# The second half of a prompt in three column tiles in place of two

## The edit

The tiles of half B become 344, 344 and 336 columns wide. Every unit that goes by tile (feed-forward, norms, GLU, output projections) follows, so B has three where it had two, and `ORDER` is woven anew from them. The cross-attention's query projection still takes 512 columns, and so waits for the second tile (first 512 columns) and the third. What belongs to the end of the prompt, the last 30 columns of the GLU, moves to the third tile, and the input is loaded in three pieces.

```diff
-TILES = {"A": [(0, 352), (352, 352), (704, 384)], "B": [(0, 512), (512, 512)]}
+TILES = {"A": [(0, 352), (352, 352), (704, 384)], "B": [(0, 344), (344, 344), (688, 336)]}
...
-            pe.wait_ge(*T.at("h", ("C", l, X, {("A", 0): 1, ("A", 1): 2, ("B", 0): 0, ("B", 1): 1}[(X, tt)])))
+            pe.wait_ge(*T.at("h", ("C", l, X, {("A", 0): 1, ("A", 1): 2, ("B", 0): 1, ("B", 1): 2}[(X, tt)])))
...
-            if (X, t) == ("B", 1):
+            if (X, t) == ("B", 2):
                 if l:
                     dve.wait_ge(*T.at("u30b", (l - 1, cc)))
-                stt(out=self.vf(NM["u30"], 120)[:, cc * 30:(cc + 1) * 30], in0=th[:, 482:512], scalar=1.0, in1=pa[:, 482:512], op0=ALU.add,
+                stt(out=self.vf(NM["u30"], 120)[:, cc * 30:(cc + 1) * 30], in0=th[:, 306:336], scalar=1.0, in1=pa[:, 306:336], op0=ALU.add,
                     op1=ALU.mult).then_inc(*T.up("u30", (l, cc)))
...
-        for t in range(2):
+        for t in range(3):
             x0, w = self.xcols("B", t)
             eng.dma_start(out=self.xT[:, :, x0:x0 + w], in_=d["x"][:, :, x0:x0 + w]).then_inc(*T.up("xB%d" % t, 0, 16))
```

More of the change, by code:

```diff
@@ L1811, in G @@
                 sp.wait_ge(*T.at("cnst", ("n", l)))
-            if cc == 3 and (X, t) == ("B", 1):
+            if cc == 3 and (X, t) == ("B", 2):
                 sp.wait_ge(*T.at("u30b", (l, 3)))
```

## The program it belongs to

```python
def trunk_layer(x, ...):
    x = x + 0.5 * swiglu(rmsnorm(x, g_ffn1), w1a, w3a, w2a)          # d_ff 4096
    h = rmsnorm(x, g_mix)
    c_a, c_g, r_q, r_k, r_v, r_g = split(h @ w_in)                   # 6 x 512
    conv_out = conv_mixer(c_a, c_g, ...)      # GLU, causal conv of 31, LayerNorm, swish
    ret_out = retention_mixer(r_q, r_k, r_v, r_g, ...)   # rotary, chunks of 128, GroupNorm, gate
    x = x + concatenate([conv_out, ret_out]) @ w_out
    x = x + cross_attn(rmsnorm(x, g_ca), mem_k, mem_v, w_cq, w_co)   # 256 memory tokens
    x = x + 0.5 * swiglu(rmsnorm(x, g_ffn2), w1b, w3b, w2b)
    return x, ...

def swiglu(h, w1, w3, w2):
    return (silu(h @ w1) * (h @ w3)) @ w2
```

## Baseline

| | before |
|---|---|
| time, median of 3 runs (lowest) | 4401.66 us (4392.22) |
| profiled execution: time, span | 4401.96, 4400.4 us |
| TensorE matmul busy | 3930.2 us (89%), 23536 matmuls |
| VectorE busy | 2019.9 us (46%) |
| ScalarE busy | 1313.3 us (30%) |
| mean granted TensorE clock, slowest core | 0.954 |
| chain that ended last | TensorE 78%, DMA 6%, VectorE 6%, ScalarE 5% |
| of it w1/w3 and w2 matmuls (L676, L689) | 37% and 19% |

### Its profile

How to read it: one execution, slowest core, us unless ns; L and a number is a source line. 1 busy time by engine, 2 the same in 40 slices (tenths; PEclk the granted TensorE clock), 3 DMA queues, 4 the chain that set the end, 5 groups by cost and what they waited for, 6 DMA issues and landing times.

```text
span 4400.4 us, 65836 instructions; the slowest of 8 cores (4380.8 to 4400.4 us)
## 1 busy us (share of the span) xinstructions
PE 3930.2 (89%) x23536; PEld 2172.8 (49%) x23536; DVE 2019.9 (46%) x3976; ACT 1313.3 (30%) x2355; POOL 266.1 (6%) x498
## 2 busy tenths in 40 slices
PE   4899647878898999899999999879999999999998
PEld 2566323444454555555664445444444555564443
DVE  2444325444335445544444555454435555444444
ACT  2111313214533122332423232144432232452211
POOL 0000000000000000000000000000000000000000
PEclk8999878879999999999999999989999999999999
DMA  9586574583463434576655533843564326332543
GB/s 203 107 145 105 74 82 77 107 189 76 116 151 67 78 71 78 112 121 106 105 104 85 78 56 91 183 85 68 141 142 86 66 46 121 74 59 39 103 91 77
DMA packets 170392, 436.40 MB, mean 99 GB/s; under 512 B 82688, under 2 KB 93696, under 8 KB 150912
## 3 DMA queue, kind: packets, MB, share of 16 engines
q0 software_dynamic: 77984, 305.43, 41.8%
q1 hardware_dynamic: 92096, 126.76, 9.9%
HBM read 708.85 MB, written 74.31 MB: 178 GB/s over the span
## 4 chain that ended last, share of the span: by engine, by line
PE 78%; DMA 6%; DVE 6%; ACT 5%; issue 3%; SPq 2%; DVEq 0%; ACTq 0%
PE ps L676 37%; PE ps L689 19%; PE ps L900 5%; PE ps L748 5%; DMA Ud<-mt 3%; PE ps L925 3%; PE ps L737 2%; DMA mring<-Td 1%; ACT hM L1233 1%; ACT L1035 1%; DVE hF L1364 1%; DMA nmk<-mt 1%; PE ps L875 1%; SPq L1833 1%; DMA nrs<-mring 1%
## 5 line engine op out<-in xcount | busy, mean ns | idle before, releaser
L676 PE MATMUL ps<-hF,fring 128*128 128x352 bf16 (+2 forms) x10240 | 1915.9, 345 | 68.4 <-DVE xT L1374 42.2
L676 PEld LDWEIGHTS ps<-hF,fring 128*128 128x128 bf16 x10240 | 1001.1, 99 | 899.7 <-issue 116.6
L1391 DVE TENSOR_TENSOR gT<-sg,ps 128x512 bf16<-128x512 f32 (+2 forms) x640 | 378.8, 593 | 1526.9 <-PE ps L676 1167.6
L689 PE MATMUL ps<-gT,fring 128*128 128x512 bf16 (+2 forms) x5120 | 982.6, 349 | 75.7 <-DVE xT L1374 40.0
L1374 DVE SCALAR_TENSOR_TENSOR xT<-ps,xT 128x384 f32<-128x384 f32 (+2 forms) x1440 | 830.9, 595 | 366.2 <-PE ps L689 199.1
L1084 ACT ACTIVATE sg<-ps 128x512 f32<-128x512 f32 (+2 forms) x640 | 336.3, 528 | 1622.1 <-PE ps L676 1600.7
L689 PEld LDWEIGHTS ps<-gT,fring 128*128 128x128 bf16 x5120 | 504.4, 100 | 505.5 <-issue 114.8
L1035 ACT ACT_TABLE_LOAD x243 | 311.8, 1283 | 4.3
L748 PE MATMUL ps<-mring,hM 128*128 128x512 bf16 (+1 forms) x1088 | 255.5, 387 | 30.3 <-DVE mt L1560 29.7
L900 PE MATMUL ps<-hM,mring 128*128 128x352 bf16 (+2 forms) x1280 | 240.9, 348 | 13.8 <-ACT hM L1233 12.8
L900 PEld LDWEIGHTS ps<-hM,mring 128*128 128x128 bf16 x1280 | 127.2, 100 | 122.2 <-issue 17.1
(11 more groups left out here) (145 smaller groups left out, 2257.0 us busy)
## 6 DMA issues: line engine op xcount, KB each, us to landing
fring<-w1a POOLq DMA_DIRECT2D x64, 512.0 KB, 6.8
fring<-w3a POOLq DMA_DIRECT2D x64, 512.0 KB, 9.8
fring<-w2a POOLq DMA_DIRECT2D x64, 512.0 KB, 9.2
CKd<-ck POOLq DMA_DIRECT2D x32, 1024.0 KB, 13.8
mring<-CKd SPq DMA_DIRECT2D x32, 1024.0 KB, 6.2
fring<-w1b POOLq DMA_DIRECT2D x64, 512.0 KB, 5.7
fring<-w3b POOLq DMA_DIRECT2D x64, 512.0 KB, 8.2
fring<-w2b POOLq DMA_DIRECT2D x64, 512.0 KB, 7.1
```

The costliest lines, as they stand in the source:

```text
L676: q = mm(PF[key][:, 0:w], lhsT=self.wk(dd)[:, k, c0:c0 + 128], rhs=hF[:, k, o:o + w], start=(k == 0), stop=(k == 7))
L689: q = mm(PF[key][:, 0:w], lhsT=wv[:, fc % 2, dc * 128:(dc + 1) * 128], rhs=self.gT[:, fc, o:o + w], start=(fc == 0), stop=(fc == 3))
L1391: tt_(out=self.gT[:, fc, o:o + w], in0=self.sg[n % 2][:, 0:w], in1=PF[key][:, 0:w], op=ALU.mult).then_inc(*T.up("gT", (s, g, fc, t), frees ...
```

## Timing with the edit

Slower: a run takes 0.75% more time than it did.

With three tiles in half B the kernel takes 1.0075 times as long as before, 95% interval 1.0054 to 1.0096: some 33 us more, slower by less than 2%. The profiled execution took 4430.65 us, and its cores lie between 4394.0 and 4429.1 us (4380.8 to 4400.4 before). In some executions of every kernel here one die (four cores) shows a lower granted clock than the other; the ratios leave these executions out, where a profile is of such a one, only its other cores are read, and a mean core over several executions is that of the dies without the lower clock.

What follows compares the result with a forecast made beforehand. TensorE was taken to set the time, busy 3930.2 of 4400.4 us, its work unchanged. 4401.7 + 25 us of new waits - 10 us of gains gave about 4417 us, range 4370 to 4470.

Steps and rivals of the forecast that it cites:

- 10 us of gains: Coarse steps removed at stage ends: some 5 us from the shorter tail, some 5 us from norms and mixer starting sooner.
- TensorE's own cost: All half B matmuls: 0.445 ns per column at 512 and 352, nothing fixed per matmul; expected change of busy time 0.
- VectorE +95 us and ScalarE +50 us: Fixed part on the engines emptying PSUM: adds, gates, norms and squares of half B; nearly all of it hidden.
- The 54 us for the adds into `xT`: VectorE's 576 wide adds become 864 narrower ones, about 513 ns each instead of 689: +54 us of VectorE work.
- New waits of w2 for the adds in half B: Half B's second projection: TensorE waits before w2 matmuls, as half A already shows; some 25 us added.
- the add's share of the time of a bank: Second projection: add against four matmuls, 0.69 of 0.92 us before, 0.51 of 0.61 after; VectorE's share 75% to 83%.
- Finer norms and mixer: Stage ends: with finer tiles norms and mixer start a little sooner, some 5 us gained.
- The end shorter by 5 us: Kernel end: the last tile's eight writes and its store shrink by about a third, some 5 us gained.
- The way to the other side: Better interleaving and new order remove the stall of about 40 us before B's w1/w3; about 4365 us; over 2% faster 0.04.

## Afterwards

### Why the prediction was nearly right, and where its steps were wrong

The forecast was 4417 us, some 15 us more than before and within 2%; measured was a ratio of 1.0075, some 33 us more. The direction was right and the time lies well inside the range, but that the number came so near is in part luck. The forecast was 25 us of new waits less 10 us of gains. On the mean core, new waits and gains nearly cancelled (TensorE's idle time in the whole kernel +1.4 us), and the loss of 24.3 us was made of two things that stood at nothing or not at all in the sum: TensorE's own work, +14.2 us, and its clock, +8.9 us.

The kernel loses 38.4 us in the fifth and sixth of the eight feed-forward stages, where half B's feed-forward runs beside half A's mixer, and wins 27.7 in the third and fourth. The main cause of the slowdown is that the four PSUM banks of the feed-forward matmuls hold only two thirds as much TensorE time: 16 w2 matmuls of 344 columns last 2.50 us where 16 of 512 last 3.62. The mixer's blocks on VectorE take it away from the banks for longer than that (the rotary, which turns the mixer's q and k by position, 5.1 us), and TensorE, which used to ride over it on those and the mixer's own matmuls, now waits. What shows it: with tiles of 512 but only three of the four banks in use for half B, TensorE's w1/w3 and w2 matmuls waited 32.4 us in the fifth and sixth stages, against 32.0 with the change and 7.3 before; its idle time there rose by 20.3 us, against 21.1 with the change, and the kernel's ratio was 1.0092. The idle time is 21.1 of the 38.4 us; clock (7.1) and work (10.4) make the rest.

- **TensorE's own cost was forecast as zero.** That step was wrong. Dividing busy time by count gave 0.445 ns per column at 512 and at 352 columns, but 2.5% of the 512-column w1/w3 matmuls ran at 1.2 GHz and only 0.9% of the 352-column ones, and that hid a fixed part. At the full clock, 2.4 GHz, the same columns took 27.63 us in 128 matmuls of 512 and 27.79 in 192 narrower ones: 2.5 ns each. The change adds 3528 matmuls (27064 weight loads against 23536), 8.8 us if all run at the full clock. The Trainium skill, TensorE: Matmul & The Clock Gate, section "Wait — 56ns, not 53.3ns?", states a fixed cost of about 2.5 ns per matmul at 2.4 GHz, and 215.7 ns from start to start at 512 columns; the trace agrees, with 27.63 us / 128 = 215.9 ns.
- **VectorE +95 us and ScalarE +50 us, nearly all hidden.** VectorE gained 63 us and ScalarE 46. The 54 us for the adds into `xT` was a slip: 864 adds of 513 ns less 576 of 689 ns are 46 us, and the measured busy time of the adds rose by 35 (865.8 against 830.9). That the work is hidden holds for the waits of TensorE's feed-forward matmuls, as the next points show. In the whole kernel it is not shown: with adds and gates of half B split, so that VectorE alone was busier, the ratio was 1.0046, and where those 20 us went is open.
- **New waits of w2 for the adds in half B, 25 us.** The place was right, w2 and w1/w3 beside half A's mixer, and so was the size for the fifth and sixth stages, where the idle time rose by 21.1 us. Behind that net figure the w1/w3 and w2 matmuls wait 24.7 us more, the sums of the norms 12.2 more and the mixer's matmuls 15.0 less. In the whole kernel the idle time grew by 1.4 us only.
- **The reason given for them was half wrong.** The prediction put them down to the add's share of the time of a bank, 75% to 83%. Splitting adds and gates until VectorE was as busy as with the change in the fifth and sixth stages (525.4 us against 526.1) left TensorE's idle time there at 50.3 us against 52.0 before. It is not how busy VectorE is, but how long it is away against how long the banks last.
- **The clock was left out.** Stretches at 1.2 GHz cost 26.7 us in the fifth and sixth stages after and 19.6 before, and 8.9 us more in the whole kernel. On core 4 the clock fell at 2526.5 us, 0.2 us after TensorE went back to work from a wait of 2.8 us. The Trainium skill, TensorE: Matmul & The Clock Gate, section "A second HAM failure mode: psum-queue depth-cycling", describes a kernel whose short idle times between groups of matmuls, as it cycles through PSUM banks, make the clock swing; at this place the trace agrees in kind. But more waits alone don't explain the cost: with three banks of 512 the idle time in these stages rose as much, and 1.2 GHz cost 19.3 us there, no more than before (7.6 us more in the whole kernel, in the second and the last stage). No run here changed the clock alone, and the cause stays open.
- **Finer norms and mixer, a gain of 5 us.** Right in kind, far too small: the third and fourth stages, half A's feed-forward with half B's mixer, became 27.7 us shorter (idle time 17.5, clock 7.4, work 2.7). With half B's mixer side alone in three tiles they became 16.7 us shorter, with the feed-forward side alone 17.9. The two sides shift each other's order of work, and which wait each removed was not isolated.
- **The end shorter by 5 us.** In part: from TensorE's last matmul to the end of the kernel 12.4 us pass where 15.7 did, 3.3 less. But a new wait takes that back. The eight writes of half B's first tile hold VectorE for 4.0 us just when the last tile's first adds are due, and TensorE stands 3.7 us before a norm's sums, with its last 16 w2 matmuls behind them in the fixed order. The idle time of the last stage stayed at 21.2 us, and with work (+3.3) and clock (+2.0) it became 5.2 us longer.
- **The way to the other side, the long stall of some 40 us in the second stage, did not come.** The waits moved: on the slowest core before, one of 39.4 us stood before w1/w3; on the slowest core after, one of 29.7 us stands before w2 and one of 22.7 before w1/w3. In the mean of the cores the stage's idle time is 181.3 us against 184.5.

In sum, for the mean core: +1.4 us idle (gains of the third and fourth stages against losses of the fifth and sixth), +8.9 clock, +14.2 work, of which up to 8.8 is the fixed cost of the matmuls; +24.3 together. Part of the remaining 5 us of work may be the last matmul before each new wait, which counts with its whole duration (318 ns in the mean for w2 at 344 columns) where one in a row counts with the 146 ns to the next; with three banks, the same matmuls as before, work in the fifth and sixth stages rose by 2.9 us too. The measured 33 us is that of the slowest core, which differs from run to run.

### What to carry to other kernels

The depth of a ring of PSUM banks is a time, not a number: banks times the matmul time that fills one. Before a tile is made narrower, compare that time with the longest block for which the engine that empties the banks is busy with other work in its queue, and don't go by its average share. A cost per instruction is read from matmuls at the full clock, one after the other; busy time over count mixes in whatever the clock did.

### What the runs showed that was not expected

- On core 4 VectorE had 217 more instructions with the change in the fifth and sixth stages, and 513 more with its adds and gates split; both raised its busy time by 31 us or 32, and only the first made TensorE's w1/w3 and w2 matmuls wait (32.0 and 4.4 us, 7.3 before).
- Taking one of four banks from half B's feed-forward matmuls cost 0.92%, as much as the whole change. It brought as much idle time in the fifth and sixth stages, and there no more time at 1.2 GHz.
- Three tiles on the mixer side of half B alone were faster than before by 0.2%, and three tiles on the feed-forward side alone cost 20.0 us on the mean core; both together cost 33 us on the slowest. In the profiled executions the figures are -8.3 and +8.0 us alone and +24.3 together, for the mean core. Such changes of a woven order don't add up, and a net of 24 us here hides +38 and -28 in neighbouring stages.
